# Prompt attention with the probabilities as the stationary operand, one division per block behind it, and 128-row score matmuls; the sample's softmax two masks earlier

### What does this kernel compute?

```python
def sparse_attend(q, kg, vg, q_pos, key_pos, rel_table):
    rel = q_pos[None, :, None] - key_pos
    bias = jnp.swapaxes(rel_table[rel_bucket(rel)], -1, -2)
    logits = (jnp.einsum('bthd,btkhd->bthk', q, kg).astype(jnp.float32) * (HEAD_DIM ** -0.5)
              + bias.astype(jnp.float32))
    logits = jnp.where((rel >= 0)[:, :, None, :], logits, NEG_INF)
    p = jax.nn.softmax(logits, axis=-1).astype(vg.dtype)
    return jnp.einsum('bthk,btkhd->bthd', p, vg)
```

### What does the change do?

1. The division moves behind PV. The 64 reciprocals and 64 row scalings on DVE go, and PE's transposes wait for the exponential alone. Once per block, DVE takes one reciprocal of 128 x 8 row sums and multiplies a PSUM bank by it into a tile `att` (step i = 12 + 8b); PE transposes that tile back in four pieces (i = 13 + 8b); the high part on ACT comes at i = 14 + 8b and the low part on DVE at 15 + 8b, instead of 12 and 13.
2. PV is turned round: `probsT` (128 x 128) is the stationary operand, the 64 columns of V move, and the result is tokens x (head, 64).
3. Scores take all 128 rows: two tiles `q_heads` hold a block's queries, head by head, zero in the rows of the other head of the pair. ACT fills them, two copies per block (`q_heads(b)`); POOL zeroes them once. They lie where a weight buffer and a split part were, so the load and split of slot SLOT_O + 1 move behind the attention.
4. `sample_softmax` moves from behind mask 6 to behind mask 4, and V buffer 3 moves to other tiles, so that batch 3 is issued between the key pages and no batch waits for `masked`.

```diff
-            if i % NPG == NPG - 1 and i // NPG < 3:
+            if i == 4 * NPG - 1:
+                sp.wait_ge(si_w, DB)
+            if i % NPG == NPG - 1 and i // NPG < 4:
                 v_pages(i // NPG)
-        sp.wait_ge(masked, 1)
-        v_pages(3)
...
         sp.wait_ge(s_lo, 1)
+        load(SLOT_O + 1)
...
+        pool.memset(qz[0][:, :, :], 0.0)
+        pool.memset(qz[1][:, :, :], 0.0).then_inc(qz_0, 1)
...
+        def q_heads(b):
+
+            if b >= 2:
+                act.wait_ge(qk, NH * (b - 1))
+            for e in range(2):
+                rows = slice(64 * e, 64 * e + 64)
+                ins = act.activation(qz[b % 2][rows, e:NH:2, :], qx[rows, :, b * P:(b + 1) * P], ACT.Copy)
+            ins.then_inc(qz_ok, 1)
...
-                if i >= 2 * NH:
-                    act.wait_ge(scaled, i - 2 * NH + 1)
+                if h == 0 and b >= 2:
+                    act.wait_ge(nrm, b - 1)
...
+            if i % NH == 2 and 2 <= i // NH + 1 < NB:
+                q_heads(i // NH + 1)
...
-            if b == NB - 2:
+            if b == NB - 4:
                 sample_softmax()
...
-                dve.wait_ge(exp_ok, n + 1)
-                self_.link(dve.reciprocal(ri[:, b % 2, h:h + 1], rs[:, b % 2, h:h + 1]))
-                row_ = lg[n % 3][:, 0:P * (b + 1)]
-                dve.tensor_scalar(row_, row_, ri[:, b % 2, h:h + 1], None, ALU.mult).then_inc(scaled, 1)
...
+            if i >= 12 and (i - 12) % 8 == 0:
+                b = (i - 12) // 8
+                dve.wait_ge(exp_ok, NH * (b + 1))
+                self_.link(dve.reciprocal(ri[:, b % 2, :], rs[:, b % 2, :]))
+                dve.wait_ge(pv, NH * (b + 1))
...
+                dve.tensor_tensor(heads, ps[:, 6 + b % 2, :].rearrange("p (h d) -> p h d", h=NH),
+                                  ri[:, b % 2, :].unsqueeze(2).to_broadcast([P, NH, DH]), ALU.mult).then_inc(nrm, 1)
...
-                    mm = pe.matmul(pair(i)[:, f:f + w], qx[lo:lo + DH, h // 2, b * P:(b + 1) * P],
-                                   kT_[lo:lo + DH, h // 2, f:f + w], start=True, stop=True)
+                    mm = pe.matmul(pair(i)[:, f:f + w], qz[b % 2][:, h, :], kT_[:, h // 2, f:f + w], start=True, stop=True)
...
-                pe.wait_ge(scaled, n + 1)
+                pe.wait_ge(exp_ok, n + 1)
...
-                    mm = pe.matmul(ps[half:half + DH, 6 + b % 2, h // 2 * P:(h // 2 + 1) * P], v_[:, k, h * DH:(h + 1) * DH],
-                                   pt[n % 2][:, k, :], start=(k == 0), stop=(k == b))
+                    mm = pe.matmul(ps[:, 6 + b % 2, h * DH:(h + 1) * DH], pt[n % 2][:, k, :], v_[:, k, h * DH:(h + 1) * DH],
+                                   start=(k == 0), stop=(k == b))
...
+            if i >= 13 and (i - 13) % 8 == 0:
+                b = (i - 13) // 8
+                pe.wait_ge(nrm, b + 1)
+                for m in range(CT):
+                    mm = tr(ps[:, 6 + b % 2, m * P:(m + 1) * P], att_[:, m * P:(m + 1) * P])
+                mm.then_inc(aT_n, 1)
```

More of the change, by code:

```diff
@@ L341, in build @@
     att_ = r.take("att", [P, DA])
+    r = rw.again()
+    qz = [r.take("q_heads0", [P, NH, P])]
+    r = rw.again(4 * 4096)
+    qz.append(r.take("q_heads1", [P, NH, P]))
     assert r.at <= rxz.start + lg_at
@@ L369, in build @@
     kws = r.take("kws", [72, 8])
+    kis_at = r.at - rh.start
     kis = [r.take(f"s_idxT{i}", [DH, PAST]) for i in range(2)]
     rsm = [r.take(f"s_relu{i}", [NH, KEYS]) for i in range(2)]
+    assert kis_at + 8 * S <= r.at - rh.start
     ssc = r.take("s_scores", [DB, KEYS])
@@ L388, in build @@
            r.take("s_v_pages1", [P, NPG, DA])]
-    vpg += [rxz.again(mid_in + 8 * S).take("s_v_pages2", [P, NPG, DA]), rxz.again(mid_in).take("s_v_pages3", [P, NPG, DA])]
+    vpg += [rxz.again(mid_in + 8 * S).take("s_v_pages2", [P, NPG, DA]), rh.again(kis_at).take("s_v_pages3", [P, NPG, DA])]
     r = rz.again()
@@ L473, in build @@
     f_c, cv, slu, prd, ghi, glo = (sem(x) for x in ("f_c", "cv", "slu", "prd", "ghi", "glo"))
-    scaled, masked, p_conv = sem("scaled"), sem("masked"), sem("p_conv")
+    masked, p_conv = sem("masked"), sem("p_conv")
     fo_t, fo_c, ffn_out, yo_t, yo_a, yo_d = (sem(x) for x in ("fo_t", "fo_c", "ffn_out_sem", "yo_t", "yo_a", "yo_d"))
@@ L559, in _ @@
         sp.dma_start(o["conv_sample"][0, :, 0:HALO - 1, :], A["cache_conv"][0, :, 1:HALO, :]).then_inc(conv_out, 16)
-        for j in range(SLOT_IN + 17, SLOT_O + 2):
+        for j in range(SLOT_IN + 17, SLOT_O + 1):
             load(j)
@@ L674, in _ @@
         split(SLOT_O)
-        split(SLOT_O + 1)
         pool.wait_ge(g_done, UNITS_TO[SLOT_O])
@@ L721, in _ @@
             tap_step(n)
-        for j in range(SLOT_O + 2, SLOT_CO):
+        for j in range(SLOT_O + 1, SLOT_CO):
             split(j)
@@ L976, in _ @@
         act.activation(adds[:, 0:DA], ps[0:64, 2, :], ACT.Copy).then_inc(sl_c, 1)
+        def q_heads(b):
[5 more added lines that the diff above has]
+            ins.then_inc(qz_ok, 1)
+        act.wait_ge(qz_0, 1)
+        q_heads(0)
+        q_heads(1)
         for i in range(len(ITEMS) + 8):
@@ L994, in _ @@
                                ACT.Copy).then_inc(t0_c, 1)
-            if i >= 12 and (i - 12) % 8 == 0:
-                b = (i - 12) // 8
-                act.wait_ge(pv, NH * (b + 1))
+            if i >= 14 and (i - 14) % 8 == 0:
+                b = (i - 14) // 8
+                act.wait_ge(aT_n, b + 1)
                 act.activation(hh[:, 0:CT, b * P:(b + 1) * P], ps[:, 6 + b % 2, :].rearrange("p (m n) -> p m n", m=CT),
@@ L1407, in _ @@
                 tap_of(1, yt1, tap1, i // 2)
-            if i >= 13 and (i - 13) % 8 == 0:
-                b = (i - 13) // 8
+            if i >= 12 and (i - 12) % 8 == 0:
[3 more added lines that the diff above has]
+                dve.wait_ge(pv, NH * (b + 1))
+                if b >= 1:
+                    dve.wait_ge(aT_n, b)
+                heads = att_[:, :].rearrange("p (h d) -> p h d", h=NH)
+                dve.tensor_tensor(heads, ps[:, 6 + b % 2, :].rearrange("p (h d) -> p h d", h=NH),
+                                  ri[:, b % 2, :].unsqueeze(2).to_broadcast([P, NH, DH]), ALU.mult).then_inc(nrm, 1)
+            if i >= 15 and (i - 15) % 8 == 0:
+                b = (i - 15) // 8
                 dve.wait_ge(aT_hi, b + 1)
@@ L1792, in _ @@
                 b, h = ITEMS[i]
-                ext, lo = P * (b + 1), 64 * (h % 2)
+                ext = P * (b + 1)
+                if h == 0:
+                    pe.wait_ge(qz_ok, b + 1)
                 if i >= 2:
```

5 lines of the change are left out of this document (1 added, 4 removed).

### What does the profiler show before the change?

One profiled execution on the slowest core, in us unless ns is written; L12 is line 12 of the kernel. 1 busy time (PEld: TensorE's weight loads), 2 busy tenths in 40 slices (PEclk: granted clock), 3 DMA queues, 4 the chain that ended last, 5 costly groups with the idle time before them and its releaser, 6 DMA issues.

```text
span 2035.9 us, 27705 instructions
## 1 busy us (share of the span) xinstructions
PE 1751.7 (86%) x10165; PEld 1556.8 (76%) x10165; DVE 1268.9 (62%) x2073; ACT 538.9 (26%) x1096; POOL 756.1 (37%) x399
## 2 busy tenths in 40 slices
PE   4399999978946988895978769999999999999984
PEld 3398899973712555565967759999999999999983
DVE  1445799999974899964365165454545454544456
ACT  3335511212301333323125124321232123112212
POOL 0412144249963256820310022443344334434420
PEclk9699999995967579997979579999999999999987
DMA  7211112212514000011100311111111111111102
GB/s 253 73 27 47 42 53 71 84 28 74 170 33 133 0 1 1 1 73 42 41 11 11 93 42 32 52 42 51 44 48 47 42 52 43 53 43 52 42 15 88
DMA packets 128873, 109.54 MB, mean 54 GB/s; under 512 B 10772, under 2 KB 110348, under 8 KB 128354
## 3 DMA queue, kind: packets, MB, share of 16 engines
q1 hardware_dynamic: 118597, 101.19, 16.3%
q10 hardware_dynamic: 10157, 6.67, 1.0%
HBM read 92.49 MB, written 16.00 MB: 53 GB/s over the span
## 4 chain that ended last, share of the span: by engine, by line
PE 58%; DVE 25%; issue 10%; ACT 3%; DMA 2%; SPq 1%; POOL 1%; DVEq 0%; ACTq 0%; POOLq 0%
PE ps L1545 44%; DVE hits L1281 4%; PE ps L1562 3%; PE ps L1537 3%; DVE conv_sum L1325 3%; PE ps L1798 2%; PE ps L1829 2%; DVE n_rstd L1130 1%; DVE n_rstd L1135 1%; DVE th_keep L1285 1%; DVE logits L1384 1%; PE ps L1645 1%; DVE tie_rank L1305 1%; PE ps L1646 1%; DVE logits L1381 1%
## 5 line engine op out<-in xcount | busy, mean ns | idle before, releaser
L1545 PE MATMUL ps<-h_hi,w_hi 128*128 128x344 f32 (+1 forms) x1752 | 564.4, 322 | 30.5 <-DVE h_lo L1354 21.8
L1545 PE MATMUL ps<-h_lo,w_hi 128*128 128x344 f32 (+1 forms) x1752 | 561.7, 321 | 0.0
L1545 PE MATMUL ps<-h_hi,w_lo 128*128 128x344 f32 (+1 forms) x1752 | 561.5, 321 | 0.0
L648 POOL TENSOR_SCALAR w_hi<-w_raw 128x1024 fp32r<-128x1024 f32 (+1 forms) x107 | 118.1, 1104 | 973.3 <-PE ps L1545 750.0
L1545 PEld LDWEIGHTS ps<-h_hi,w_hi 128*128 128x128 f32 (+1 forms) x1752 | 329.8, 188 | 35.4 <-issue 22.3
L1545 PEld LDWEIGHTS ps<-h_lo,w_hi 128*128 128x128 f32 (+1 forms) x1752 | 329.8, 188 | 2.4
L1545 PEld LDWEIGHTS ps<-h_hi,w_lo 128*128 128x128 f32 (+1 forms) x1752 | 330.0, 188 | 0.4
L650 POOL TENSOR_TENSOR w_lo<-w_raw,w_hi 128x1024 fp32r<-128x1024 f32 (+1 forms) x107 | 286.9, 2681 | 8.9
L1507 DVE TENSOR_TENSOR xT<-xT,ps 128x344 f32<-128x344 f32 x264 | 135.4, 513 | 174.3 <-PE ps L1545 173.4
L1488 DVE SCALAR_TENSOR_TENSOR up_conv<-up,fw,up_conv 128x1024 f32<-128x1024 f32 x44 | 61.9, 1407 | 201.7 <-ACT upl L1085 201.7
L1545 PE MATMUL ps<-g_hi,w_hi 128*128 128x344 f32 x528 | 169.8, 322 | 9.5 <-POOL g_lo L740 8.6
(11 more groups left out here) (321 smaller groups left out, 2855.4 us busy)
## 6 DMA issues: line engine op xcount, KB each, us to landing
w_raw<-in_w_up SPq DMA_DIRECT2D x44, 512.0 KB, 3.9
w_raw<-in_w_in SPq DMA_DIRECT2D x24, 512.0 KB, 3.8
w_raw<-in_w_down SPq DMA_DIRECT2D x22, 512.0 KB, 3.7
s_k_page<-in_cache_k SPq DMA_DIRECT2D x32, 256.0 KB, 2.7
s_v_pages<-in_cache_v SPq DMA_DIRECT2D x32, 256.0 KB, 3.0
x_spill<-xT SPq DMA_DIRECT2D x1, 4128.0 KB, 12.5
xT<-x_spill SPq DMA_DIRECT2D x1, 4128.0 KB, 13.6
x_tok<-in_x_prompt SPq DMA_DIRECT2D x2, 2048.0 KB
```

What stands on the lines that cost most here:

```text
L648: pool.tensor_scalar(view(wh), view(wr), 1.0, 0.0, ALU.mult, ALU.add).then_inc(w_hi, 1)
L1545: mm = pe.matmul(out, view(w)[:, k, m0:m0 + m], x(k), start=(k == 0 and q == 0), stop=(k == ktiles - 1 and q == 2))
```

### How fast was the old version?

| | us |
|---|---|
| median of 3 runs | 2040.68 (2039.55 to 2043.28) |
| the profiled execution | 2037.75 |
| its span, first to last instruction | 2035.9 |
| outside the span | 1.85 |

### What was predicted before the run?

Bound by the sample chain, then in attention by TensorE at a low clock (blocks 1 to 3), DVE (4 to 6), TensorE (7). Sample -24.4 and attention -28.4 give -52.8: 1985.0 profiled, 1988 median, range 1966 to 2014.

### Faster or slower?

Run time went down by 2.9%.

The changed kernel took 1980.32 us (median of 4 runs, 1978.18 to 1989.3) against 2041.98 us (2039.55 to 2045.61) for the kernel before in the same rounds: a ratio of 0.9705, 95% interval 0.9671 to 0.9739. The profiled execution took 1980.32, with a span of 1978.3. The prediction was 1988, range 1966 to 2014, so it held; what follows shows that its two large terms were both off, in opposite directions: the sample part gave 18.5 us for 24.4, the attention 36.8 for 28.4.

What follows compares the result with a forecast made beforehand.

Steps and rivals of the forecast that it cites:

- sample part: Softmax, PV, s_att and bias table form one chain; starting the softmax two masks earlier gains 24.4 us.
- block 0: First attention block, with short items and POOL queueing: 0.5 us less.
- block 1: Attention block bound by TensorE at the low clock; 0.3 us saved per item gives 2.4 us.
- blocks 2 and 3: Attention blocks hanging on the clock: 16.5 us gained at the full level with DVE deciding, 4.8 at the low level.
- blocks 4 to 6, with the normalisation: DVE-bound attention blocks: removing reciprocals and scalings saves 14.0 us, the once-per-block normalisation on DVE adds 2.5.
- block 7 and the end: Last, TensorE-bound block: cheaper matmuls and no scaling in the last items' chain, against added transposes and normalisation: 1.5 us less.
- hand-overs and ACT's copies: Attention costs: late hand-overs of 0.3 us per block add 2.5, ACT's head copies add 1.5.
- A: Forecast case: full clock granted from block 2 on; 1985.0 us profiled, 1988 as median; chance 0.48.
- B: Clock stays low in blocks 1 to 3, so the gain is 42.6 us in all: 1998 us; chance 0.26.
- Rival E: Turned PV, with half the moving columns, costs TensorE its clock in blocks 4 to 7 too: 2095 us; chance 0.06.
- ACT's copies: Two head copies per block, 1.44 us per block, mostly hidden; exponentials waiting behind them cost 0.25 x 6 = 1.5 us.
- Matmuls: Block 7: 128-row scores save 0.16 us per item, 0.22 with turned PV; PV passes no shorter than now.

Runs made afterwards that it cites:

- part 4 alone: Kernel before with only the sample softmax moved behind mask 4 and V buffer 3 on other tiles: 2015.66 us, ratio 0.987.
- the copies parted: Changed kernel with ACT's two copies into the padded tiles in steps 1 and 3 of a block, each behind the copy of probsT: 1978.43 us.
- the two mendings: Changed kernel with the first four V batches issued behind all key pages and ACT's padded-tile copies apart, behind the probsT copies: 1974.8 us, ratio 0.9674 to kernel before.

### Why was the prediction right, and where it was not?

In all, 52.8 us were forecast for the profiled execution and 57.4 came. The parts:

| term | forecast | trace after |
|---|---|---|
| sample part | -24.4 | -18.5 |
| block 0 | -0.5 | -1.7 |
| block 1 | -2.4 | -4.3 |
| blocks 2 and 3 | -16.5 | -17.4 |
| blocks 4 to 6, with the normalisation | -11.5 | -10.6 |
| block 7 and the end | -1.5 | -2.8 |
| hand-overs and ACT's copies | +4.0 | inside the blocks |
| behind the attention | 0 | -2.3 |

That the total came so near is in part luck: the sample part missed by 5.9 one way and the attention by 8.4 the other, and the stage behind the attention, where a second trace of the changed kernel is 7 us longer than the first, added 2.3 that nobody forecast. (Block 7's own terms, -1.5 + 1.7 - 1.5, add up to -1.3 and not to the -1.5 that I wrote.)

**Sample part.** The mechanism was right: only DVE's order held the softmax back, the pages came in time, and s_att stood behind PV, not behind mask 7, whose last row ends at 604.2. Two sizes were off. The additive term came at 572.3, not at 569.3, but not for the extra batch. The first row of the key pages, before and then after, stands 2.8 us later:

```profile
499.92 1.97 PE L1537 MATMUL ps<-ident,s_k_page 128*128 128x128 f32 x8
```

```profile
502.72 1.97 PE L1563 MATMUL ps<-ident,s_k_page 128*128 128x128 f32 x8
```

In the traces of all the kernels here this start lies anywhere from 499.9 to 503.7, with the change and without it, so I count it as scatter of the stages ahead. From there to the additive term it took 67.4 before and 69.6 after, 2.2 more for the 2.0 that I priced; 1.1 of it is TensorE's waits for key pages and 0.6 a stretch of 64 short passes (4.43 us for 3.84). From the softmax to PV it took 8.4 and not 6.3: the last row of the softmax, 0.22 us long where it stood before, is 2.18 here and ends with POOL's tap beside it (577.33); in the old place POOL's taps had ended by then. I had carried the 6.3 over without asking who would be its neighbours. PV took 30.7, for 30.3. PV's end, 611.5, and TensorE's waits for the normalisation, 0.84 us at most, stayed inside the limits that would have refuted the forecast. The traces of other kernels with the same program up to here have 18.8 (three of them), 19.0, 19.9 and 22.2, and the kernel with part 4 alone 23.0, so the term scatters by some 4 us and the forecast lay above all of them.

**Clock (A or B).** A was right: block 2 ran at 1.00 and in 22.2 us. But my reason was half of it. I wrote that the mixture of 128-row scores, transposes and turned PV would bring the rise. The four kernels with per-item scaling separate them. By clock in block 2: 0.50 with 64-row scores and the old PV, 0.94 with 128-row scores and the old PV, 0.50 with 64-row scores and the turned PV, 0.82 with both. So the scores bring it, and the turned PV does not.

**Rival E.** I gave 0.06 to the turned PV costing the clock in blocks 4 to 7 and priced it at 2095. The kernel without the padding took 2092.8, at 0.50 throughout the attention. The mechanism was right, and the price too, though in part by luck: blocks 4 to 7 took 223 us and not 235, and the gains elsewhere were smaller than I had set against them. What the runs add is that the turned PV does this with 64-row scores only, and what kept it from happening in the changed kernel is part 3, which I had put down for 0.16 us an item. That was the term most wrongly sized: it is worth 112 us here, though only 8 in the kernel before.

**Blocks 4 to 6.** -10.6 for -11.5, and the working holds in the main. I took 0.48 us as the turn that a scaling costs and the rest as queueing; in the run without POOL's taps, the scaling that meets POOL's addition ends 0.47 after it. Alone, at 0.69, it is longer than its turn, so of the 1.26 in the earlier trace rows a little under half was standing in line, not most of it. Putting the division back costs 12.5, for 14.0. The taps grew from 1.69 us to 2.26 as the queueing moved to them, and two typical steps of block 6 took 4.51 for 4.43. The term mis-sized here is ACT's copies: I put 1.5 on all of them, and with the copies parted the two steps with their wait are 3.7 and 2.3 us shorter.

**Matmuls.** I expected PV passes no shorter than now. In block 7:

```profile
817.45 1.94 PE L1826 MATMUL ps<-kT,q_heads 128*128 128x512 f32 x4
819.23 1.04 PE L1563 MATMUL ps<-ident,logits 128*128 128x128 f32 x8
820.10 1.90 PE L1855 MATMUL ps<-v,probsT 128*128 128x64 f32 x16
821.83 1.94 PE L1826 MATMUL ps<-kT,q_heads 128*128 128x512 f32 x4
```

From start to start an item is 4.38, and was 4.82 in block 7 before. From the start of the 16 PV passes to that of the next scores it is 1.73. I had compared the rows' lengths, 1.90 and 1.96, whose ends are modelled, instead of starts. The old PV of the earlier trace rows started at 875.67 and the next scores at 877.57, 1.90 later. Scores and transposes are shorter too, so that an item gained 0.44 and not the 0.22 of the forecast, which is where block 7's surplus comes from.

The Trainium skill, "TensorE: Matmul & The Clock Gate", section LDWEIGHTS, lets a weight load take its columns over 1.2 GHz, 107 ns for 128, which for 16 would be an estimate of 1.71: these rows agree with 1.73, and the halved moving columns bought nothing like a half. At a granted clock of 0.50 the rows decide otherwise: in block 7 of the kernel with 64-row scores, 16 such passes take 3.44 from start to start.

**What stays open.** All runs of the changed kernel lie between 1978.2 and 1990.1, those of the kernel before between 2035.7 and 2045.6, and those of the two mendings together 15 us apart. In two traces of the changed kernel itself block 3 reads 26.2 and 29.5, and over the kernels that hardly differ from it there 24.8 to 30.1, with a dip of the clock after a wait of TensorE; why a wait sometimes costs the clock and sometimes not wasn't settled. Nor was what in the 128-row scores brings the clock back.

### What carries over to other kernels?

Read the granted clock by stretch before pricing matmuls: an edit that costs or saves a tenth of a microsecond per matmul can decide between 1.2 and 2.4 GHz for a whole phase, and the same edit was worth 8 us in one kernel and 112 in another, depending on what stood beside it. Test the parts of a combined change alone and in pairs; here the change without its 128-row scores made the kernel 2.5% slower. Before reading a mean of durations, look whether it mixes rows that ran alone with rows that waited. When instructions are moved, price them with the neighbours they get in the new place, and when one is taken out of a queue that two engines share, expect the other entries to grow.

### What was not expected of the hardware?

With 64-row scores and a PV of 64 moving columns, TensorE was busy 100% for about 308 us on end at a granted clock of 0.50. With zeros in the other 64 rows of the scores' stationary operand, the same loop ran at 0.84 to 1.00 after the first block, while busy less (15.56 of 22.22 in block 2). DVE's scaling of 128 x 896 takes 0.69 us alone and 2.56 when it begins while POOL's addition of 2.36 runs, which it outlasts by 0.47: beside POOL the recorded length of such a row says more of its neighbour than of itself.
